# A two-block hybrid transformer kernel: the first score step of the differential attention is moved behind the turn steps of the retention

**Trace summary.** One profiled execution on the slowest core, in us unless ns is written; L12 is line 12 of the kernel. 1 busy time (PEld: TensorE's weight loads), 2 busy tenths in 40 slices (PEclk: granted clock), 3 DMA queues, 4 the chain that ended last, 5 costly groups with the idle time before them and its releaser, 6 DMA issues.

```text
span 2119.9 us, 38391 instructions
## 1 busy us (share of the span) xinstructions
PE 2037.2 (96%) x16700; PEld 1895.3 (89%) x16700; DVE 1183.1 (56%) x1541; ACT 869.6 (41%) x1264; POOL 201.0 (9%) x218
## 2 busy tenths in 40 slices
PE   4999999999989999899999999999999999999998
PEld 4999989999879998799988999899988999888997
DVE  4476355674365557754536655555568545356555
ACT  3544224443144345553423443443446443324443
POOL 0300013000100002400101000000013111110000
PEclk9999999999999999999999999999999999999999
DMA  4545445444446554333323566465544333235663
GB/s 158 176 161 175 158 145 179 159 161 164 154 150 190 187 180 155 109 121 100 106 86 130 178 187 190 144 191 183 184 155 143 101 101 101 101 120 159 180 194 133
DMA packets 347582, 320.53 MB, mean 151 GB/s; under 512 B 9899, under 2 KB 317592, under 8 KB 347416
## 3 DMA queue, kind: packets, MB, share of 16 engines
q1 hardware_dynamic: 345640, 317.60, 47.0%
q10 hardware_dynamic: 1776, 0.48, 0.1%
HBM read 317.01 MB, written 1.05 MB: 150 GB/s over the span
## 4 chain that ended last, share of the span: by engine, by line
PE 93%; DVE 2%; ACT 1%; issue 1%; DMA 1%; POOL 1%; ACTq 0%; SPq 0%; DVEq 0%; POOLq 0%
PE banks L1087 24%; PE banks L1088 24%; PE banks L1089 24%; PE banks L1082 10%; PE banks L1537 3%; PE banks L1108 3%; DVE ring_low L1968 1%; PE banks L1265 1%; PE banks L1252 1%; POOL stat_all L2517 1%; ACT ring_high L1665 1%; DMA pos_i<-in_positions 1%; PE banks L1603 0%; PE banks L1261 0%; PE banks L1141 0%
## 5 line engine op out<-in xcount | busy, mean ns | idle before, releaser
L1968 DVE TENSOR_TENSOR ring_low<-ring,ring_high 128x2048 fp32r<-128x2048 f32 x272 | 628.0, 2310 | 380.8 <-ACT ring_high L1665 379.2
L1087 PE MATMUL banks<-h_high,ring_high 128*128 128x256 f32 x2720 | 780.3, 287 | 0.0
L1088 PE MATMUL banks<-hT_low,ring_high 128*128 128x256 f32 x2720 | 769.7, 283 | 0.0
L1089 PE MATMUL banks<-h_high,ring_low 128*128 128x256 f32 x2720 | 769.5, 283 | 0.0
L1665 ACT ACTIVATE ring_high<-ring 128x2048 fp32r<-128x2048 f32 x272 | 519.0, 1908 | 212.8 <-PE banks L1089 137.5
L1087 PEld LDWEIGHTS banks<-h_high,ring_high 128*128 128x128 f32 x2720 | 521.6, 192 | 6.4 <-issue 2.6
L1088 PEld LDWEIGHTS banks<-hT_low,ring_high 128*128 128x128 f32 x2720 | 521.5, 192 | 1.8 <-issue 0.5
L1089 PEld LDWEIGHTS banks<-h_high,ring_low 128*128 128x128 f32 x2720 | 521.0, 192 | 0.0
L1665 ACT ACTIVATE scratch<-banks 128x256 f32<-128x256 f32 (+3 forms) x302 | 129.9, 449 | 313.3 <-PE banks L1108 125.9
L1087 PE MATMUL banks<-ring_high,h_high 128*128 128x256 f32 (+1 forms) x768 | 241.5, 314 | 2.3 <-DVE hT_low L1968 2.3
L1088 PE MATMUL banks<-ring_low,h_high 128*128 128x256 f32 (+1 forms) x768 | 235.5, 307 | 0.0
(11 more groups left out here) (191 smaller groups left out, 1852.4 us busy)
## 6 DMA issues: line engine op xcount, KB each, us to landing
ring<-in_w_in SPq DMA_DIRECT2D x122, 1024.0 KB, 5.0
ring<-in_ffn_w_gu SPq DMA_DIRECT2D x176, 512.0 KB, 4.8
ring<-in_ffn_w_down SPq DMA_DIRECT2D x44, 1024.0 KB, 4.8
ring<-in_w_out SPq DMA_DIRECT2D x16, 1024.0 KB, 4.8
ring<-in_w_branch SPq DMA_DIRECT2D x12, 1024.0 KB, 4.9
ring<-in_w_br_mla SPq DMA_DIRECT2D x4, 1024.0 KB, 5.2
ring<-in_w_br_fox SPq DMA_DIRECT2D x4, 1024.0 KB, 5.0
ring<-in_w_br_dn SPq DMA_DIRECT2D x4, 1024.0 KB, 4.8
```

The costliest lines, as they stand in the source:

```text
L1087: pe.matmul(acc, lhs[0], rhs[0], start=start, stop=False)
L1088: pe.matmul(acc, lhs[0], rhs[1], start=False, stop=False)
L1089: return pe.matmul(acc, lhs[1], rhs[0], start=False, stop=stop)
L1968: return dve.tensor_tensor(o, i0, i1, op)
```

**Old kernel.**

| | before |
|---|---|
| median of 3 runs | 2121.1 us (2116.92 to 2121.72) |
| the profiled execution, its time / its span | 2121.72 us / 2119.9 us |
| TensorE (PE) busy | 2037.2 us, 96% of the span |
| VectorE (DVE) busy | 1183.1 us, 56% |
| ScalarE (ACT) busy | 869.6 us, 41% |
| GpSimd (POOL) busy | 201.0 us, 9% |
| chain that ended last | PE 93%, DVE 2%, ACT 1%, issue 1%, DMA 1%, POOL 1% |
| granted TensorE clock, mean | 0.987 |

**Task.**

```python
def hybrid_layer(x, norm_g, w_in, attn_lambda, attn_subln_g, conv_w, w_branch, w_out, layer):
    h = rms_norm(x, norm_g)
    proj = h @ w_in                                   # 1024 x 8704
    (aq, ak, av, az, cx, cb, cc, cz, rq, rk, rv, rz, gates) = jnp.split(proj, split_points, axis=-1)
    a = diff_attention(aq, ak, av, lam, attn_subln_g, lam_init) * jax.nn.silu(az)   # 4 heads, 2 query blocks
    c = short_conv(cx, cb, cc, conv_w) * jax.nn.silu(cz)
    r = retention(rq, rk, rv) * jax.nn.silu(rz)                                    # 4 heads, 2 chunks
    g = jax.nn.sigmoid(gates)
    merged = sum(g[i] * (branch[i] @ w_branch[i]) for i in range(3))
    return x + merged @ w_out

# differential attention, for each query block and head
#   sc = q @ k.T for the two halves of a head; p = softmax(masked sc)
#   w = p[0] - lam * p[1]; out = w @ v
```

**Change tried.** The step `("S", "diff", 0)` stood ahead of `("RT", 0)`, outside the list that `merge` spreads. It now stands behind `("RT", 1)`, as the first step of that list. The list is one step longer, so `merge` puts its fillings, the dense steps, elsewhere: dense step 9 now comes between `("S", "diff", 1)` and `("T", "diff", 0)`, and dense step 28, which stood between the attention and the retention, is one of the fillings of the retention.

```diff
 STEPS1 = (
-    [s for s in boundary(("wl",), 0, *LEADS1) if s[0] != "wl"] + dense(0, 6) + [("AT", 0), ("d", 6), ("AT", 1), ("d", 7), ("S", "diff", 0), ("RT", 0), ("d", 8), ("RT", 1)]
-    + merge(attention_slots("diff")[1:], dense(9, 28)) + [("d", 28)]
+    [s for s in boundary(("wl",), 0, *LEADS1) if s[0] != "wl"] + dense(0, 6) + [("AT", 0), ("d", 6), ("AT", 1), ("d", 7), ("RT", 0), ("d", 8), ("RT", 1)]
+    + merge(attention_slots("diff"), dense(9, 28))
     + merge([("RI", 0), ("RK",), ("RI", 1), ("RV", 0), ("RC",), ("RF", 0), ("RV", 1),
-             ("RF2", 0), ("RF", 1)], dense(29, 34))
+             ("RF2", 0), ("RF", 1)], dense(28, 34))
```

**Predicted.** The prediction took TensorE to bound both layers; -0.9 + 4.2 + 2.0 = +5.3 us per layer, less 0.3, gave +10 us over two layers and 2131 us, range 2125 to 2137 us.

**Outcome.** Change in run time: +0.84%.

The changed kernel takes 2139.7 us (median of 6 runs, 2133.75 to 2142.34) beside 2121.03 us of the kernel before (6 runs, 2116.92 to 2125.61): 18.7 us more, a ratio of 1.0084 with a 95% interval of 1.0069 to 1.0099. It is slower, by 0.8%.

What follows compares the result with a forecast made beforehand.

Steps and rivals of the forecast that it cites:

- the long wait: Scores 1, behind scores 0 on banks 4 and 5, waits for VectorE's weight split: about 4.2 us per layer.
- the second wait: The retention's state product waits for bank 6, which ScalarE empties behind a split: about 2 us per layer.
- what is removed: Waits at the second retention turn (0.66 us) and the second weights' turn (0.28 us) go: about 0.9 us per layer.
- the sum: Per layer -0.9 + 4.2 + 2.0 = +5.3 us, less 0.3 for rounding and overlaps; two layers give +10 us.

**Why the prediction was wrong.**

**The main cause.** The change makes TensorE, the engine that bounds these layers, stand idle twice in each of the two layers, and in its trace each gap is paid for twice: once as idle time, and again because the granted clock falls from 2.4 to 1.2 GHz and some microseconds of the work behind the gap run at that level. In these two layers of the two traces the idle time grew by 10.1 us (5.2 and 4.85 us per layer), and the same matmuls, partly run at the half clock, took another 7.5 us (3.3 and 4.2 us). Together that is 17.6 us of the 20.3 us between the two profiled executions, for a measured difference of medians of 18.7 us.

**Right: the long wait and its reason.** The forecast was that scores 1, now directly behind scores 0 on the same two banks, would wait about 4.2 us for VectorE, which first does a weight split. The trace has 4.45 us in both layers. With the split put behind VectorE's part of scores 0 the wait fell to 0.67 us and the kernel took 2126.4 us instead of 2139.7 us.

**Right: the second wait.** Without dense step 28 in between, the retention's state product waits until ScalarE, behind a split, has emptied the bank of the last attention turn: forecast 2.0 us, found 1.71 us in both layers. The inner products in front of it filled 0.72 us, not the 0.5 us assumed. With dense step 28 moved alone the kernel took 5.0 us more than before, 3.4 us of it idle time.

**Right: what is removed.** The wait of 0.66 us ahead of the second retention turn and the one of 0.28 us ahead of the turn of the second weights are gone; in layer 2 the latter had been 0.65 us. They were small beside what came in.

**Wrong: the sum.** It took a wait in TensorE's queue to cost its own length and nothing more. It added lengths of waits only, +5.3 us per layer less 0.3, and gave 10 us, a time of 2131 us and a range up to 2137 us; measured were 2139.7 us. The idle time came out as forecast, 10.1 us in the two layers; that it fits so closely is partly luck, as the long wait was 0.25 us longer and the short one 0.3 us shorter than forecast. The term that was missing, put at nothing without a reason, is the slow work behind each gap: 7.5 us in the two layers. The sign could be read from the trace before: the granted clock there was below 1.00 behind some stretches where TensorE had been idle (0.83 from 600 to 610 us, behind a gap of 2.5 us), while it was 1.00 in the two stretches that the change touches, so it could only get worse there. What the term costs was shown by filling both gaps with products that nobody reads. The banks came free as late as in the changed kernel, the clock stayed at 1.00, the two layers took 5.2 and 4.8 us more than before instead of 8.5 and 9.0 us, and the kernel took 2133.7 us instead of 2139.7 us.

The Trainium skill, page "TensorE: Matmul & The Clock Gate", section "What's actually happening", says that the half clock is the resting state and that activity releases it. The traces agree: 1.00 ahead of the first gap, 0.50 behind it, 1.00 again after 4.3 us of work in layer 1 and 6.3 us in layer 2.

The size of the term can be worked out from the timelines. At the half clock one dense product started every 0.21 us, at the full clock every 0.12 us, so 0.43 of a slow stretch is lost time. In layer 1 work ran slowly from 98.8 to 103.1 us and from 222.6 to 226.0 us, together 7.7 us; in layer 2 from 393.8 to 400.1 us and from 519.6 to 523.0 us, together 9.7 us. That makes an estimate of 3.3 and 4.2 us, and 3.3 and 4.2 us were found. Other products lose a different share: the eight small ones of the state product took 1.07 us in layer 1, and 0.66 us in layer 2, where the clock fell only behind them.

**What stays open.** The remaining 1.4 and 1.5 us lie outside the changed steps. The 1.4 us, between the two layers, is slow work alone: the trace after shows a clock of 0.50 behind a gap of 3.17 us at the start of layer 2 (around 336 us), where the trace before had the same gap, 3.17 us long, and a clock of 1.00. Behind layer 2 TensorE is busy for 2.5 us longer and idle for 1.0 us less. Differences of this size are found from one execution to the next: of 23 executions of the kernel before, those with a mean granted clock of 0.990 took 2116.6 to 2118.5 us, those with 0.984 took 2124.5 to 2125.8 us. The kernel with filled gaps had the fall at the start of layer 2 as well (0.83 from 320 to 340 us), and came out 2.7 us above its sum. The clock doesn't seem to explain that excess, as this kernel's executions have about the same mean clock as those before (medians of 0.9865 and 0.986); in its trace TensorE is also idle for 0.7 us more between the two layers and 2.6 us more behind the second, for a cause that was not looked for. Whether a shift of 10 us in time makes later falls more likely was not tried.

**What to carry to other kernels.**

Where TensorE bounds the time, cost a new wait in its queue as its length plus, possibly, a stretch at the half clock, and let the range hold both. With the score step moved alone, 4.45 us of waiting cost 6.3 and 7.1 us in the two layers; with the dense step moved alone, 1.7 us cost 1.7 us in one layer and 3.3 us in the other. Before moving two steps next to each other, look up whether they share a PSUM bank and what the reader of that bank does first: its place in the reader's queue sets the wait, and one swap there took back 13.3 us. A dense step that seems to be mere filling may be what hides a bank's release.

**What the runs showed of the hardware.**

There is one trace of each of the six kernels. Behind a gap of 1.71 us the granted clock fell to 1.2 GHz in three of six cases: in both layers of the changed kernel, in one of two with dense step 28 moved alone, and in neither layer with the split put behind the scores. Behind the gap of 3.17 us at the start of layer 2 it fell in five of six traces, and not in the trace before. All four gaps of 4.45 us, two in each of two kernels, had it. In these traces the length of a gap of 1.7 to 3.2 us doesn't decide whether the clock falls.

When it falls differs too. In the changed kernel it fell about 2 us into the long gap of layer 1 and about 4 us into that of layer 2; in layer 2 the short gap was over and TensorE had worked for 1.3 us when it fell. The section of the Trainium skill named above ("TensorE: Matmul & The Clock Gate", "What's actually happening") says that the chip's watch over the activity runs freely and is not started by the kernel; traces in which like gaps end differently agree with that.
